# Sparse-attention mixer inside a streamed projection: phases in another order, selections spread over them, value pages requested a few at a time

### Which function is being tuned?

```python
def _dsa(q, k, v, iq, ik, iw, q_pos, k_pos):           # group C
    topk = min(DSA_TOPK_MAX, Lk // 4)                   # 128 for the prompt, 129 for a sample
    def one(args):                                      # one block of 128 queries
        qi, iqi, iwi, pi = args
        rel = relu(einsum('nqhe,nke->nqhk', iqi, ik) * (IDX_HD ** -0.5))      # 8 index heads of 64
        score = einsum('nqhk,nqh->nqk', rel, iwi * (IDX_HEADS ** -0.5))
        score = where(k_pos <= pi, score, -inf)
        _, idx = lax.top_k(score, topk)                 # which keys a query may look at
        kg, vg = gather(k, idx), gather(v, idx)
        logits = einsum('nqhd,nqkd->nhqk', qi, kg) * (d ** -0.5)
        p = softmax(where(ok, logits, -inf))            # 4 heads of 128
        return einsum('nhqk,nqkd->nqhd', p, vg)

def _layer(x, past, prm):
    p = _split_cols(einsum('nld,dc->nlc', rmsnorm(x, g), w_in))
    ret_o = _retention(...)          # group A
    sb_o = _stick_breaking(...)      # group B
    dsa_o = _dsa(...)                # group C: prompt of 512 tokens; 8 samples of 4 tokens over 4 cached pages each
    rw_o = _rwkv7(...)               # group D
    mix = concatenate([ret_o * silu(..), sb_o * silu(..), dsa_o * silu(..), rw_o * silu(..)])
    return x + einsum('nlc,cd->nld', mix, w_out)
```

### What does the change do?

Block 0 has 128 keys and selects 128, so its index scores are no longer computed. The phases follow a table: index 1, index 2, attention 0, index 3, attention 1, pages, attention 2, attention 3. Scores alternate between two buffers. The 16 rounds of block 1 lie beside index 2 (8) and attention 0 (8), those of block 2 beside index 3 and attention 1, those of block 3 beside the eight samples of the page phase (2 each), those of the samples beside attention 2 and 3 (8 each). Index matmuls go in pairs to two banks of PSUM. The ring of page buffers has 4 instead of 6 slots; the second copy of the 64 index-key columns is made by GpSimd instead of a second DMA, and TensorE waits for that copy. The 32 requests for value pages (64 KB each), before all at once after the pages, are issued one or two at each of the 24 marks of attention 2 and 3, into free tiles and the ring. The index queries of the samples move to `scratch`, and GpSimd waits for eight gated tiles before it fills them.

```diff
-RING_C = 6
+RING_C = 4
+    PLAN = (("index", 1), ("index", 2), ("attend", 0), ("index", 3), ("attend", 1), ("page", 0), ("attend", 2), ("attend", 3))
+    BESIDE_HEADS = (2, 1, 1, 1, 1, 2)
...
+        self.scores = (self.ft[:, 11, :], self.ft[:, 5, :])
+        self.values = [self.ft[:, 6 + s, 0:PAST] for s in range(5)] + [ring[:, PAST * s:PAST * s + PAST] for s in range(3)]
...
# TensorE: the pages' body is the same, in a generator; its transposes wait for the copy by GpSimd
-                pe.wait_ge(self.loaded[g % RING_C], 32 * (g // RING_C + 1))
+                    pe.wait_ge(self.doubled, g + 1)
...
-        for h in range(8):
-            index(0, h)
-            yield 3
-        for q in range(1, QB + 1):
-            for h in range(8 if q < QB else 0):
-                index(q, h)
-                yield 3 if q == 1 else 2
-            for h in range(6):
-                attend(q - 1, h)
-                yield (1, 2, 2, 2)[q - 1]
-                apply(q - 1, h)
-                yield (1, 3, 3, 3)[q - 1]
...
-        yield 2
-        for _ in range(16):
-            yield 1
+        for kind, q in self.PLAN:
+            if kind == "index":
+                for h in range(0, 8, 2):
+                    index(q, h)
+                    index(q, h + 1)
+                    yield 3 if q == 1 else 2
+                    yield 3 if q == 1 else 2
+            elif kind == "attend":
+                for h in range(6):
+                    attend(q, h)
+                    yield 2 if q == 0 else 3
+                    apply(q, h)
+                    yield 2 if q == 0 else 3
+            else:
+                yield from pages()
+        yield 4
+        yield 4
         yield 2
         yield 2
         pe.wait_ge(self.normed, 17)
...
# VectorE
+        def choose(q, rounds):
+            score, w = (scores[0], W) if q == QB else (scores[q % 2], P * (q + 1))
+            at = begun.get(q, 0)
+            begun[q] = at + rounds
+            take_top(dve, step, at + rounds, self.top[:, 0, :], score[:, 0:w], work[:, 0:w], first=at)
...
+        def attend(q):
+            chosen = q + 1 if q < 2 else QB
             for h in range(6):
                 if h < 4:
-                    bias(q - 1, h)
-                if q < QB and h < 5:
-                    take_top(dve, step, 3 * h + 3, self.top[:, 0, :], s, work[:, 0:w], first=3 * h)
-                if q < QB and h == 5:
-                    take_top(dve, step, TOPK // 8, self.top[:, 0, :], s, work[:, 0:w], first=15)
+                    bias(q, h)
                 yield
                 if h < 4:
-                    normalize(q - 1, h)
+                    normalize(q, h)
+                choose(chosen, self.BESIDE_HEADS[h])
+                if chosen < QB and h == 5:
+                    shut(chosen)
                 yield
...
-        for r in range(16):
-            take_top(dve, step, r + 1, top[:, 0, :], score[:, 0:W], work_s[:, 0:W], first=r)
-            yield
+                    add(q, h)
+                    if q == 2:
+                        choose(1, 1)
+                    elif q == 3:
+                        choose(2, 1)
+                    yield
...
# GpSimd
+        for g in range(NB * PAGES):
+            page = self.pages[:, g % RING_C, :]
+            pool.wait_ge(self.loaded[g % RING_C], 16 * (g // RING_C + 1))
+            pool.tensor_copy(page[:, DSA_W:DSA_W + 64], page[:, 2 * P:DSA_W]).then_inc(self.doubled, 1)
...
# SyncE
-            sp.dma_start(self.pages[:, slot, DSA_W:DSA_W + 64], rows[:, 2 * P:DSA_W]).then_inc(self.loaded[slot], 16)
...
-        for u in range(NB * PAGES):
-            page = sp.value_load(k.pages[0:1, u:u + 1], min_val=0, max_val=POOL - 1)
-            valued(self.ft[:, u // PAGES, P * (u % PAGES):P * (u % PAGES) + P], self.cache[bass.ds(l * POOL + page, 1)].rearrange("a t w -> (a t) w")[:, P:2 * P])
+        yield
+        sp.wait_ge(self.scored, NB)
+        u = 0
+        for mark in range(2 * 12):
+            while 3 * u < 4 * (mark + 1):
+                valued(self.values[u // PAGES][:, P * (u % PAGES):P * (u % PAGES) + P], rows(u)[:, P:2 * P])
+                u += 1
+            yield
```

More of the change, by code:

```diff
@@ L1677, in __init__ @@
         self.paged, self.copied_v, self.copied_s, self.related, self.rectified_s, self.scored, self.finished = (next(take) for _ in range(7))
-        self.turned_p, self.copied_p, self.applied_p, self.valued = (next(take) for _ in range(4))
+        self.turned_p, self.copied_p, self.applied_p, self.valued, self.doubled, self.emptied = (next(take) for _ in range(6))
         self.loaded = [next(take) for _ in range(RING_C)]
@@ L1682, in __init__ @@
         self.tm = k.R1[:, 0:1640].rearrange("p (a c) -> p a c", c=328)
[L1683 to L1686, removed]
-        self.qn = k.R1[:, 6280:6408]
[L1688 to L1694, removed]
+        self.qs = k.R1[:, 1640:2664].rearrange("p (s h c) -> p s h c", s=NB, h=4)
+        self.wx = k.R1[0:NS, 2664:3688].rearrange("p (s c) -> p s c", s=NB)
+        self.neg = k.R1[:, 3688:4712].rearrange("p (x c) -> p x c", x=2)
+        ring = k.R1[:, 4712:4712 + 384 * RING_C]
+        self.pages = ring.rearrange("p (x c) -> p x c", c=384)
+        self.rel = ring[:, 0:1024].rearrange("p (x c) -> p x c", x=2)
+        self.small = k.R1[:, 6248:6256].rearrange("p (x c) -> p x c", x=2)
+        self.top = k.R1[:, 6256:6272].rearrange("p (x c) -> p x c", x=2)
+        self.wv = k.R1[0:NS, 6272:6280]
+        self.qn = k.R1[:, 6280:6408]
+        self.iq = k.scratch[:, 1, 0:256].rearrange("p (s r j t) -> p s r j t", s=NB, r=2, j=4)
+        late = k.R0[:, 14 * NT:R0_SIZE]
         self.prob = late[:, 0:1024].rearrange("p (x c) -> p x c", x=2)
         self.probT = late[:, 1024:2048].rearrange("p (x c) -> p x c", x=2)
+        self.work = late[:, 2048:2048 + NT + 7]
         self.keys, self.ikeys = self.prob, self.probT
-        self.work_s = late[:, 0:NT + 7]
         self.probT_s = late[:, 552:1192].rearrange("p (g c) -> p g c", c=P)
-        self.score = k.R0[:, 18 * NT:18 * NT + NT]
+        self.scores = (self.ft[:, 11, :], self.ft[:, 5, :])
+        self.values = [self.ft[:, 6 + s, 0:PAST] for s in range(5)] + [ring[:, PAST * s:PAST * s + PAST] for s in range(3)]
         self.logit = k.scratch[:, 0, :]
@@ L1721, in index @@
         def index(q, h):
[L1722 to L1725, removed]
+            u, w, r = 8 * (q - 1) + h, P * (q + 1), h % 2
+            if u >= 2:
+                pe.wait_ge(self.rectified, u - 1)
+            pe.matmul(bank[:, r, 0:w], ft[64 * r:64 * r + 64, 7 + h // 2, P * q:P * q + P], ft[64 * r:64 * r + 64, 6, 0:w],
                       start=True, stop=True).then_inc(self.multiplied, 1)
@@ L1732, in attend @@
                     pe.wait_ge(self.biased, u)
+                if q < 2 and h == 0:
+                    pe.wait_ge(self.rectified, 16 + 8 * q)
                 pe.matmul(bank[:, 1, 0:w], ft[:, h, P * q:P * q + P], ft[:, 4, 0:w], start=True, stop=True).then_inc(self.looked, 1)
@@ L1738, in attend @@
                     pe.wait_ge(self.copied, v)
+                if v == 8:
+                    pe.wait_ge(self.emptied, 1)
                 for b in range(q + 1):
@@ L1748, in apply @@
                     pe.wait_ge(self.kept, v)
+                if v == 8:
+                    pe.wait_ge(self.finished, 1)
                 for b in range(q + 1):
@@ L1799, in pe, with pages @@
-        yield 2
-        for _ in range(16):
-            yield 1
+        def pages():
+            pe.wait_ge(self.cleared, 3 + 3 * NB)
+            pe.wait_ge(self.kept, 8)
+            for s in range(NB):
+                last = pe.matmul(bank[0:NS, 0, NS * s:NS * s + NS], self.iq[:, s].rearrange("p r j t -> p (r j t)"), ft[:, 6, NP:NT], start=True, stop=True)
+            last.then_inc(self.related_n, 1)
+            pe.matmul(bank[:, 1, 0:NS], self.qn, ft[:, 4, NP:NT], start=True, stop=True).then_inc(self.looked_n, 1)
+            yield 3
+            pe.wait_ge(self.arranged, 1)
+            pe.wait_ge(self.rectified_n, 1)
+            for s in range(NB):
+                last = pe.matmul(bank[:, 0, 256:256 + NS], self.wx[:, s, :], self.rel_n[:, NS * s:NS * s + NS], start=(s == 0), stop=(s == NB - 1))
+            last.then_inc(self.scored_n, 1)
+            pe.wait_ge(self.kept_n, 2)
+            for s in range(NB):
+                if s >= 1:
+                    pe.wait_ge(self.rectified_s, s)
+                for p in range(PAGES):
+                    g = PAGES * s + p
+                    pe.wait_ge(self.doubled, g + 1)
+                    if p == 0 and s >= 1:
+                        pe.wait_ge(self.copied_s, s)
+                    pe.transpose(bank[:, 0, P * p:P * p + P], self.pages[:, g % RING_C, 0:P], k.c("ident"))
+                    pe.transpose(bank[:, 1, P * p:P * p + P], self.pages[:, g % RING_C, 256:384], k.c("ident")).then_inc(self.paged, 1)
+                    if p == 1:
+                        yield 1
+                yield 2
```

(164 more changed lines are left out.)

1 line of the change is left out of this document (removed).

### Where does the old version spend its time?

The page is one execution under the profiler, slowest core; times in us unless marked ns, Lnnn a source line. Parts: engine busy times, 40 slices in busy tenths (PEclk is TensorE's granted clock), DMA queues, the critical chain, the costliest instruction groups (busy, mean ns, idle before and its releaser), DMA issues. The chain is left out here.

```text
span 3141.4 us, 62551 instructions
## 1 busy us (share of the span) xinstructions
PE 2842.2 (90%) x25896; PEld 2665.1 (85%) x25896; DVE 1489.0 (47%) x2600; ACT 914.1 (29%) x1740; POOL 110.2 (4%) x155
## 2 busy tenths in 40 slices
PE   5998999999896898889979989999989959888998
PEld 5998989997785887879979989899977759788997
DVE  5322352225744485973343324421377245769533
ACT  3212252123221253232232224421332214422322
POOL 2100000000000000000001000100000000000001
PEclk7999999999998799989989999999999969999999
DMA  5323324532233122024333133354322422210443
GB/s 175 98 55 79 106 73 138 148 97 72 51 96 101 48 73 93 3 90 134 111 80 88 48 93 93 81 169 131 80 65 59 125 54 62 81 62 3 143 135 130
DMA packets 416914, 284.37 MB, mean 91 GB/s; under 512 B 44701, under 2 KB 386765, under 8 KB 413039
## 3 DMA queue, kind: packets, MB, share of 16 engines
q1 hardware_dynamic: 415710, 269.80, 31.2%
q10 hardware_dynamic: 912, 10.50, 0.9%
HBM read 244.04 MB, written 36.18 MB: 89 GB/s over the span
## 5 line engine op out<-in xcount | busy, mean ns | idle before, releaser
L319 PE MATMUL acc<-h_hi,in_w_hi 128*128 128x272 f32 x3968 | 900.8, 309 | 61.7 <-DVE h_lo L651 35.2
L319 PE MATMUL acc<-h_hi,in_w_lo 128*128 128x272 f32 x3968 | 833.7, 292 | 0.0
L319 PE MATMUL acc<-h_lo,in_w_hi 128*128 128x272 f32 x3968 | 833.6, 292 | 0.0
L319 PEld LDWEIGHTS acc<-h_hi,in_w_hi 128*128 128x128 f32 x3968 | 639.9, 193 | 125.6 <-issue 49.2
L319 PEld LDWEIGHTS acc<-h_lo,in_w_hi 128*128 128x128 f32 x3968 | 638.0, 193 | 0.0
L319 PEld LDWEIGHTS acc<-h_hi,in_w_lo 128*128 128x128 f32 x3968 | 634.6, 193 | 0.0
L349 DVE TENSOR_TENSOR in_w_lo<-in_w_raw,in_w_hi 128x512 fp32r<-128x512 f32 x496 | 349.1, 710 | 509.9 <-ACT in_w_hi L345 507.2
L345 ACT CAST in_w_hi<-in_w_raw 128x512 fp32r<-128x512 f32 x496 | 303.3, 617 | 506.3 <-PE acc L319 369.1
L319 PE MATMUL dr_bank<-over_both,out_weights 128*128 128x272 f32 x1984 | 280.2, 288 | 1.2 <-DVE over_both L690 1.2
L319 PEld LDWEIGHTS dr_bank<-over_both,out_weights 128*128 128x128 f32 x1984 | 260.8, 188 | 1.5 <-DVE over_both L690 1.5
L319 PE MATMUL dr_bank<-out_tiles,out_weights 128*128 128x272 f32 x1088 | 172.3, 294 | 3.8 <-DVE out_tiles L690 3.8
(11 more groups left out here) (396 smaller groups left out, 3427.9 us busy)
## 6 DMA issues: line engine op xcount, KB each, us to landing
in_w_raw<-in_w_in SPq DMA_DIRECT2D x488, 256.0 KB, 2.9
region<-in_cache_sb_kv SPq DMA_DIRECT2D x128, 256.0 KB, 3.1
regions<-in_w_out SPq DMA_DIRECT2D x128, 256.0 KB, 2.8
regions<-in_cache_dsa SPq DMA_DIRECT2D x64, 160.0 KB, 2.2
region<-x_spill SPq DMA_DIRECT2D x32, 272.0 KB, 3.4
x_spill<-region SPq DMA_DIRECT2D x32, 272.0 KB, 2.1
mix_spill<-mix SPq DMA_DIRECT2D x6, 1088.0 KB, 5.4
mix_back<-mix_spill SPq DMA_DIRECT2D x6, 1088.0 KB, 8.7
```

Source lines behind the costliest of these rows:

```text
L319: last = pe.matmul(self.place(i)[:, c, 0:HALF_N], w[:, u % RING, t, :], part[f][:, HALF_N * c:HALF_N * c + HALF_N], start=first and w is k ...
```

### What were the times without the change?

| what | value |
|---|---|
| device time, median of 3 | 3130.25 us (3114.84 to 3135.64) |
| span of the profiled execution | 3141.4 us |
| TensorE busy with matmuls | 2842.2 us, 90% of the span |
| VectorE busy | 1489.0 us, 47% |
| ScalarE busy | 914.1 us, 29% |
| GpSimd busy | 110.2 us, 4% |
| mean granted TensorE clock | 0.945 |
| DMA share of 16 engines | 31.2% on the main queue, mean 91 GB/s |

### What was expected?

TensorE, busy for 90% of the span, was taken as the bound. About 131 us removed and 25 us of new waits added: 3130 - 131 + 25 = 3024 us, 2985 to 3075 in 8 of 10 cases.

### What happened to the run time?

The kernel now needs 4.2% less time.

The changed kernel takes 2995.19 us (median of four, 2993.45 to 2998.23) against 3130.73 us: a ratio of 0.9582, 95% interval 0.9558 to 0.9606. Its profiled execution spans 2991.6 us, with the mean granted clock at 0.966 instead of 0.945. The profiled execution of the kernel before was a long one: its span of 3141.4 us lies above the longest of its four timed executions (3135.64), so the two profiles differ by 149.8 us where the medians differ by 135.5.

The account below looks back on a forecast made before the run.

Parts of the forecast that it names:

- Two causes of the wait, in series: End of group C: late weights behind 32 value-page requests, then selection rounds and softmax tail; 66 of 68.1 us removed.
- Half clock behind the wait: After the samples' softmax wait: about 31 us at clock 0.50 run at full clock, saving 15 us a layer, 30 in all.
- Wait of the product on the copied probabilities: Attention: fewer selection rounds before VectorE's softmax steps remove 25 of 33.6 us, and 5 of slow clock behind it.
- Index scores of block 0: Index phase: leaving out sixteen index matmuls of block 0 with their gaps saves 5 us.
- New waits: Page phase rounds, GpSimd's copy in a smaller ring, last rounds and softmax tail: 25 us added with their slow clock.
- The rival way: VectorE or page ring falls behind: about 8 us at each of 16 samples, ending near 3150 us; no separate chance given.

### Why was the prediction right: the end of group C, and what it missed?

The forecast was 3024 us, 2985 to 3075; 2995.2 was measured.

**Main cause.** The kernel went from 3130.7 to 2995.2 us mainly because one wait is gone. Before the change 32 requests for value pages stood in the SyncE queue in front of the weights, and 16 selection rounds ran at the end of the sparse-attention group; TensorE stood still for 34 us in each layer until the samples' softmax came, and then ran at half clock up to the next head group. After the change it neither waits there nor slows down: 34 + 15.3 us in the first layer, of 78.6 that this head group got shorter.

**Two causes of the wait, in series: right.** The forecast read a jam in the request queue and then selection rounds from two idle times, 28.8 us of ScalarE and 15.6 us of VectorE. The SyncE queue of the kernel before shows the jam, with no request for weights between 976 and 1012.8 us:

```profile
975.99 0.38 SPq L336 DMA_DIRECT2D in_w_raw<-in_w_in  x1
977.16 35.35 SPq L176 DMA_DIRECT2D regions<-in_cache_dsa  x32
1012.76 0.38 SPq L336 DMA_DIRECT2D in_w_raw<-in_w_in  x1
```

With the 32 value requests alone spread in the old kernel, the wait fell from 34 to 18.4 us a layer and the time by 23 us. With the requests put back to one place in the new kernel, they held the queue for 35.4 us, TensorE stopped for 19.2 us in the first layer, and 3036 us came out. With the samples' selection alone put back to the end, TensorE waited 18.7 us a layer and 3043 us came out. Neither part alone would have given the result.

**Half clock behind the wait: 30 us forecast, 30 between the two profiles (39.0 to 23.7 and 38.7 to 23.7 us), with an incomplete cause and some luck.** The forecast took the low clock for an after-effect of the wait. In the old kernel with 31 of the 32 value products of a layer left out, after the same wait of 33.9 us, the clock was back at 1.00 in about 4 us, in both layers of its one execution. With the index matmuls of the new kernel issued apart, the clock fell to 0.50 in that stretch without any wait. So the row of value products has a part in keeping it low, but it does not decide alone: in the old kernel with only the requests spread, the stretch took 38.9 us in one layer and 25.8 in the other, behind equal waits of 18.4 us and with all products, and in the new kernel with the requests at one place 23.7 and 34.6 us. What decides stays open. Executions of the old kernel ranged from 3111.9 us at a mean clock of 0.954 to 3148.4 us at 0.942, so the size of this term is that of the profiled execution. That the stretch ran at 1.00 in both layers of the new kernel is part of its gain, and nothing in the forecast made sure of it.

**Wait of the product on the copied probabilities: mis-sized.** With fewer selection rounds beside each head, 25 us of this wait (attention's last matmul for ScalarE's copy) and 5 of slow clock were taken away; the wait went from 33.6 to 19.0 us, that is 14.6. What the rest of it waits for was not tried.

**Index scores of block 0: mis-sized.** For leaving them out 5 us were forecast; by their spacing of 2.87 us, of which the three units of the projection between them take 2.25, they cost 5 us in each layer, 10 in all.

**Pairs of index matmuls: missed.** The forecast has no term for issuing them in pairs to two banks. A pair takes rows 0 to 63 and 64 to 127 of the array, and its records last 1.13 us together where one matmul alone took 1.12; with pairs on one half they lasted 1.98. By spacing that is 12.3 us a layer, of which 7 arrive at the page phase (123.7 us apart, 116.4 in pairs); TensorE's waits on VectorE and ScalarE there are 3.1 us longer with the pairs, and the rest is open. Issuing them apart cost 26 us in the median, part of it by the low clock at the end (the fastest of its four executions, 3009.0 us, is 14 above the new kernel); pairs on one half cost 6. A net price of the pairs finer than that stays open. The Trainium skill, in "TensorEngine Tiling (Array Packing)", Key Properties, says that different tiles can load weights and multiply in parallel; the trace agrees, with 1.13 against 1.98 us. The same page of the Trainium skill, Gotcha 1, has different row tiles write to different PSUM banks, as the two matmuls of a pair do here; no run tried one bank.

**New waits: overrated.** 25 us were added for the page phase, GpSimd's copy and the softmax tail. GpSimd's copy is waited for 0.4 us in all; the tail ends 2.8 us before it is needed; the attention's first matmul waits 4.8 us for VectorE where it waited 4.1. The rival way, VectorE or the page ring behind at each sample, did not occur: in the page phase, with two selection rounds more at each sample, VectorE's busy time rose from 12.8 to 37.4 us, but the phase still took 62.7 us (63.0 before), since TensorE is busy in 62.4 of them.

The miss of 29 us in the medians is the 25 us of waits that did not come, the pairs and block 0 on the one side, and the copy's wait on the other. What remains of the first layer's 78.6 us after the wait, the clock, 7.3 us of copy waits, 5 of block 0 and 12.3 of pairs is 5 us; the short dips of the clock behind the old kernel's waits (0.81, 0.91 and 0.90 in windows of attention 0, 1 and 2, where it is now 1.00, 0.96 and 1.00) would account for it, but no run took them alone.

### What carries over to other kernels?

When a wait ends a phase, follow what each engine in the chain waited for, back to the queue: here nearly half of a wait that seemed to be VectorE's was requests of data not yet needed, in front of weights that were. Work whose result is needed late (the selection for the last phase) belongs beside phases in which its engine has room, and the room is read from busy times by phase. Independent matmuls with a contraction of 64 are worth issuing next to each other on different halves of the rows: here with a bank each that took 12 us a layer off TensorE's own pace, of which 7 reached the end of the phase, because part of it went into waits on the engines behind. Whether one bank would do was not tried.

### What did the runs show of the hardware?

- The granted clock can be 0.50 while the records show TensorE busy throughout: 10.0 of 10.0 us from 990 to 1000 in the changed kernel with its index matmuls issued apart, in the stretch of the value products. In the kernel before with 31 of a layer's 32 such products left out, it was 1.00 about 4 us after a wait of 33.9 us; with all of them, behind a wait of 18.4 us, it was 1.00 after about 5 us in one layer and at 0.50 for 26 us in the other. The Trainium skill, "TensorE: Matmul & The Clock Gate", Part 1, has two states in its table, half and full rate; the windows agree, with 0.50 or 1.00, and means between them where a window holds a change.
- Requests for value pages (64 KB each) followed each other on the SyncE queue every 1.1 us: 32 of them took 35.4 us, though the request itself shows 0.33 us, and the request for weights behind them went out only after the last.
- Two fp32 matmuls with 64 rows each, on different halves, ran in the time of one: 1.13 against 1.12 us at 512 columns; on the same half they took 1.98 us.
